# Router and first expert passes of a streaming encoder layer: the written order is rearranged

## What was changed

No work is added or left out but one set of narrow products (`expert_weights(2)`); the rest is order. (1) Part 0's picks are no longer interrupted by a copy, `places(0)` stands inside the last output projection, and `expert_ids(0)` before the logits of tile 3. (2) The one-hot matrix of pass 0 gets a buffer of its own, where the second buffer of `h2` was, so VectorE waits for `h2_out1` before it writes there. (3) `mark_slots(2)` and `expert_ids(2)` move ahead of the gate weights; pass 2 fetches its weights apart, like passes 0 and 1 (`AHEAD` = 3 in the place of 2). (4) `expert_turn(0)` and the first half of `expert_down(0)` move ahead of `expert_up(1)`, the second half behind it; `expert_ids(3)` stands in the middle of `expert_up(1)`. (5) ScalarE copies both halves of `xgT` for pass 1. (6) Gather 0 is told that it reads 384 rows at most. SyncE's lines are split and issue the same loads in the same order.

```diff
@@ -197,6 +197,8 @@
         hidT, _, e2 = sb("expert_hiddenT", [P, 2, FE // P, P], at=e2)
         assert e2 <= e
         last_hot, _, last_hot_end = sb("last_rows_one_hot", [P, NT, P], at=e2)
+        onehot0, _, e2 = sb("first_slot_one_hot", [P, FIRST, P], BF16, at=e2)
+        assert e2 <= e
         lgt, _, e = sb("router_logits", [P, NT, NG + NE], at=e)
...
+
+        def slots_of(q):
+            return onehot0[:, :, :] if q == 0 else onehot[:, q % 2, :, :]
...
-            def expert_down(q):
-                drained(pe, ("hT", q))
+            def expert_down(q, halves=(0, 1)):
                 both = experts_of(q)
-                for e in sorted(set(both)):
-                    s, n = down_home[e]
-                    pe.wait_ge(S(f"down{s}_in"), 16 * n)
-                for hf in range(2):
+                if 0 in halves:
+                    drained(pe, ("hT", q))
+                    for e in sorted(set(both)):
+                        s, n = down_home[e]
+                        pe.wait_ge(S(f"down{s}_in"), 16 * n)
+                for hf in halves:
                     o = fill(("ye", q, hf), 6 + hf)
                     for j in range(FE // P):
                         for e, t in zip(both, TILES):
...
@@ -1026,10 +1032,11 @@
             out_proj_last(0, 4)
             turn_h2(NT - 2, 0)
             turn_h2(NT - 2, 1)
-            out_proj_last(4, 4)
+            out_proj_last(4, 2)
+            places(0, 0, FIRST)
+            out_proj_last(6, 2)
+            expert_ids(0)
             logits(NT - 2)
-            places(0, 0, FIRST)
-            expert_ids(0)
             turn_h2(NT - 1, 0)
             turn_h2(NT - 1, 1)
             logits(NT - 1)
@@ -1037,12 +1044,21 @@
             places(1, FIRST, NT)
             expert_up(0, 0, 2)
             expert_ids(1)
-            expert_up(0, 2, KD)
-            expert_weights(0)
-            expert_weights(1)
+            expert_up(0, 2, 5)
             expert_ids(2)
+            expert_up(0, 5, KD)
             expert_in(1)
-            for q in range(1, PASSES + 1):
+            expert_turn(0)
+            expert_down(0, (0,))
+            for q in range(AHEAD):
+                expert_weights(q)
+            expert_up(1, 0, 4)
+            expert_ids(AHEAD)
+            expert_up(1, 4, KD)
+            expert_ids(AHEAD + 1)
+            expert_in(2)
+            expert_down(0, (1,))
+            for q in range(2, PASSES + 1):
                 if q == PASSES - 1:
                     expert_turn(q - 1)
                     expert_down(q - 1)
@@ -1050,13 +1066,9 @@
                     pe.wait_ge(S("max_count"), 1)
                     fullest = pe.value_load(ri[0:1, 60:61], min_val=0, max_val=TOK)
                     continue
-                if 2 <= q < PASSES:
+                if q < PASSES:
                     expert_ids(q + AHEAD)
-                if q < PASSES:
                     expert_up(q)
-                if q == 1:
-                    expert_ids(AHEAD)
-                    expert_ids(AHEAD + 1)
                 expert_turn(q - 1)
...
             sp.wait_ge(S("v_out"), 16 * NT)
             load_down(LOADS[4])
             filled(sp, last_use[G_WO1])
-            for n in (3, 4, 5):
+            load_gate_up(LOADS[3])
+            for n in (4, 5):
                 load_gate_up(LOADS[n])
             filled(sp, ("lg", NT - 1))
             load_down(LOADS[5])
...
                 drained(pool, ("ids", q))
-                g.indirect_dma_start(out=xg[:, q % 2, :], out_offset=None, in_=h2_d,
+                rows = FIRST * P if q == 0 else TOK
+                g.indirect_dma_start(out=xg[:, q % 2, :], out_offset=None, in_=h2_d[0:rows, :],
                                      in_offset=bass.IndirectOffsetOnAxis(ap=ri[:, 16 + q:17 + q].bitcast(U32), axis=0),
-                                     bounds_check=TOK - 1, oob_is_err=False).then_inc(S(f"xg{q % 2}_in"), 16)
+                                     bounds_check=rows - 1, oob_is_err=False).then_inc(S(f"xg{q % 2}_in"), 16)
 
...
-            for hf in range(2):
-                full(act, ("xgT", 0, hf))
-                free(a(xgT[:, 0, 4 * hf:4 * hf + 4, :], bank[hf][:, :].rearrange("p (k c) -> p k c", k=4), ACT.Copy), ("xgT", 0, hf))
+            def place_all_x(q):
+                for hf in range(2):
+                    full(act, ("xgT", q, hf))
+                    free(a(xgT[:, q, 4 * hf:4 * hf + 4, :], bank[hf][:, :].rearrange("p (k c) -> p k c", k=4), ACT.Copy),
+                         ("xgT", q, hf))
+
+            place_all_x(0)
...
-            for q in range(PASSES + 1):
+            silu(0)
+            place_all_x(1)
+            place_hidden(0)
+            place_y(0)
+            silu(1)
+            place_x(2)
+            for q in range(2, PASSES + 1):
...
-                if q >= 2:
-                    filled(dve, ("ids", q - 2) if q >= 4 else ("weights", q - 2))
+                if q >= AHEAD:
+                    filled(dve, ("ids", q - 2) if q >= AHEAD + 2 else ("weights", q - 2))
                 t = FIRST if q == 0 else NT
                 for e, at, rows in segments(q):
                     n = rows.stop - rows.start
-                    ins = v.tensor_tensor(onehot[:, q % 2, 0:t, rows], slot_f[:, at:at + n].unsqueeze(1).broadcast_to([P, t, n]),
+                    ins = v.tensor_tensor(slots_of(q)[:, :, rows], slot_f[:, at:at + n].unsqueeze(1).broadcast_to([P, t, n]),
                                           place_e[:, 0:t, e:e + 1].broadcast_to([P, t, n]), ALU.is_equal)
                 ins.then_inc(S("slot_one_hot"), 1)
...
@@ -2344,16 +2368,17 @@
 
             norm2(NT - 2)
             first_picks(0, FIRST)
+            second_picks(0, FIRST)
             h2_half(NT - 2)
-            second_picks(0, FIRST)
+            places(0, 0, FIRST)
+            dve.wait_ge(S("h2_out1"), 16 * (NT // 2))
+            mark_slots(0)
             residual_last()
-            take_logits(NT - 2)
-            places(0, 0, FIRST)
+            slot_tokens(0)
             dve.wait_ge(S("norm2_sq"), NT)
             mean(A_SSQ + NT - 1, A_MS + NT - 1, 1, DEC, D, "norm2_mean")
-            mark_slots(0)
+            take_logits(NT - 2)
             scale2(NT - 1)
-            slot_tokens(0)
             h2_half(NT - 1)
             shifts()
             take_logits(NT - 1)
@@ -2367,6 +2392,7 @@
             link(v.tensor_tensor(R("DIF"), R("DIF"), R("HOT")[:, :, 0:NG], ALU.mult))
             slot_tokens(1)
             v.tensor_reduce(R("VE"), R("DIF"), AX.X, ALU.add).then_inc(S("router_sub"), 1)
+            mark_slots(2)
             dve.wait_ge(S("router_exp"), 2)
             VE, VS, VD, VW1, VW2 = (R(name) for name in ("VE", "VS", "VD", "VW1", "VW2"))
             link(v.tensor_reduce(VS, R("SUB"), AX.X, ALU.add))
@@ -2374,6 +2400,7 @@
             link(v.tensor_tensor(VD, VD, VS, ALU.mult))
             link(v.reciprocal(VW1, VD))
             link(v.tensor_tensor(VW2, VW1, VE, ALU.mult))
+            slot_tokens(2)
             part = [tokw[:, :, 3 + k:3 + 3 * NE:3] for k in range(3)]
             v.tensor_tensor(R("GATE"), R("A1"), VW1.broadcast_to([P, NT, NE]), ALU.mult)
             link(v.tensor_tensor(R("TMP"), R("A2"), VW2.broadcast_to([P, NT, NE]), ALU.mult))
@@ -2383,15 +2410,6 @@
             link(v.tensor_copy(part[1], R("PART")))
             link(v.tensor_tensor(R("PART"), R("PART"), part[1], ALU.subtract))
             v.tensor_copy(part[2], R("PART")).then_inc(S("token_weights"), 1)
-            slot_weights(0)
-            mark_slots(2)
-            slot_weights(1)
-            slot_tokens(2)
-            mark_slots(AHEAD)
-
-            drained(dve, ("pos", 1))
-            link(v.tensor_reduce(col(A_MAX), R("REST")[:, 0, :], AX.X, ALU.max))
-            v.tensor_copy(ri[:, 60:61], col(A_MAX)).then_inc(S("max_count"), 1)
 
             def hide(q):
                 if not 0 <= q < PASSES:
@@ -2413,28 +2431,38 @@
...
-            for q in range(PASSES + 1):
+            hide(0)
+            for q in range(AHEAD):
+                slot_weights(q)
+            mark_slots(AHEAD)
+            drained(dve, ("pos", 1))
+            link(v.tensor_reduce(col(A_MAX), R("REST")[:, 0, :], AX.X, ALU.max))
+            v.tensor_copy(ri[:, 60:61], col(A_MAX)).then_inc(S("max_count"), 1)
+            slot_tokens(AHEAD)
+            mark_slots(AHEAD + 1)
+            slot_tokens(AHEAD + 1)
+            mark_slots(AHEAD + 2)
+            hide(1)
+            place_x2(2)
+            place_y(0)
+            for q in range(2, PASSES + 1):
                 if q == PASSES - 1:
                     place_y(q - 1)
                     hide(q)
                     continue
-                if q == 0:
-                    hide(0)
-                    place_x2(1)
                 slot_tokens(q + AHEAD)
                 mark_slots(q + AHEAD + 1)
                 if q == PASSES - 2:
                     last_rows()
-                if q > 0:
-                    hide(q)
```

(5 more changed lines are left out.)

12 lines of the change are left out of this document (6 added, 6 removed).

## What the kernel has to compute

```python
xp = xp + mo                                   # mixers' output projection, residual
xp = xp + hier_moe(rms_norm(xp, norm2_w[i]), *moe_w)

def hier_moe(h, w_rg, b_rg, w_re, b_re, w_gate, w_up, w_down):
    lg = hf @ w_rg + b_rg                      # 4 groups
    g_idx = argmax(lg);  p_grp = softmax(lg)[g_idx]
    le = (hf @ w_re + b_re)[..., g_idx, :]     # 4 experts of that group
    top_v, top_i = lax.top_k(le, 2)
    w_sel = softmax(top_v) * p_grp
    gate = ...                                 # w_sel at the two experts picked, of 16
    hid = silu(h @ w_gate[e]) * (h @ w_up[e])  # 1024 -> 256, for every expert e
    hid = hid * gate
    return sum over e of hid @ w_down[e]       # 256 -> 1024
```

## Where the time went without the edit

| | us |
|---|---|
| three runs | 585.84, 584.69, 582.48 (median 584.69) |
| profiled execution | 585.58 |
| its span | 583.8 |
| TensorE busy | 538.0 (92%) |
| VectorE, ScalarE, GpSimd busy | 270.3, 163.1, 99.7 |
| mean granted TensorE clock | 0.965 |

### Its profile

One profiled execution on the slowest core, in us unless ns is written; L12 is line 12 of the kernel. 1 busy time (PEld: TensorE's weight loads), 2 busy tenths in 40 slices (PEclk: granted clock), 3 DMA queues, 4 the chain that ended last, 5 costly groups with the idle time before them and its releaser, 6 DMA issues.

```text
span 583.8 us, 8734 instructions
## 1 busy us (share of the span) xinstructions
PE 538.0 (92%) x3215; PEld 298.6 (51%) x3215; DVE 270.3 (46%) x814; ACT 163.1 (28%) x439; POOL 99.7 (17%) x133
## 2 busy tenths in 40 slices
PE   3999999989999999999999999975779999999982
PEld 2877765547787866445555555543233333333320
DVE  2332565777677645345355555364433322221127
ACT  5312254334232221134443443211111112111213
POOL 4000003333333221000000000110112322212113
PEclk9999999999999999999999998985779999999997
DMA  9924023004003001662472111959169999998364
GB/s 303 379 48 145 0 79 138 0 2 145 1 2 144 2 2 57 213 228 72 173 260 74 51 59 55 358 186 418 49 207 286 370 394 366 368 377 300 59 183 169
DMA packets 38319, 98.10 MB, mean 168 GB/s; under 512 B 8703, under 2 KB 10930, under 8 KB 38246
## 3 DMA queue, kind: packets, MB, share of 16 engines
q1 hardware_dynamic: 30392, 78.25, 36.7%
q0 software_dynamic: 3984, 11.48, 7.7%
q10 hardware_dynamic: 3902, 7.82, 3.6%
HBM read 84.99 MB, written 16.55 MB: 174 GB/s over the span
## 4 chain that ended last, share of the span: by engine, by line
PE 88%; issue 4%; DVE 3%; DMA 2%; ACT 1%; POOL 1%; SPq 0%; DVEq 0%; POOLq 0%; ACTq 0%
PE bank L1000 15%; PE bank L600 11%; PE bank L892 10%; PE bank L493 8%; PE bank L1022 8%; PE bank L615 5%; PE bank L586 5%; PE bank L689 3%; PE bank L508 3%; PE bank L837 2%; PE bank L856 2%; PE bank L982 2%; PE bank L820 2%; PE bank L499 1%; DMA expert_x<-h_rows,router_index 1%
## 5 line engine op out<-in xcount | busy, mean ns | idle before, releaser
L1000 PE MATMUL bank<-gate_up,expert_xT 128*32 128x512 f32 x384 | 81.7, 616 | 0.0
L1000 PE MATMUL bank<-weight_ring,expert_xT 128*32 128x512 f32 x384 | 74.7, 616 | 2.1 <-issue 2.1
L600 PE MATMUL bank<-hT,weight_ring 128*128 128x288 f32 x256 | 70.5, 412 | 0.0
L892 PE MATMUL bank<-weight_ring,mixT 128*128 128x512 f32 x128 | 61.7, 617 | 0.0
L600 PEld LDWEIGHTS bank<-hT,weight_ring 128*128 128x128 f32 x256 | 46.9, 190 | 12.0 <-issue 1.5
L1284 POOL TENSOR_TENSOR small<-small 128x1 f32<-128x1 f32 (+5 forms) x25 | 20.2, 808 | 184.0 <-DVE small L1836 183.8
L493 PE MATMUL bank<-hT,weight_ring 128*128 128x288 f32 x192 | 47.3, 407 | 0.6 <-ACT gla_v L1466 0.6
L1022 PE MATMUL bank<-down,expert_hiddenT 128*32 128x512 f32 x312 | 45.2, 612 | 0.9 <-ACT expert_hiddenT L1763 0.9
L493 PEld LDWEIGHTS bank<-hT,weight_ring 128*128 128x128 f32 x192 | 36.2, 190 | 10.9 <-issue 1.1
L1000 PEld LDWEIGHTS bank<-weight_ring,expert_xT 128*32 128x32 f32 x384 | 19.4, 113 | 35.0 <-issue 34.8
L892 PEld LDWEIGHTS bank<-weight_ring,mixT 128*128 128x128 f32 x128 | 23.0, 194 | 22.3 <-issue 21.8
(11 more groups left out here) (351 smaller groups left out, 853.1 us busy)
## 6 DMA issues: line engine op xcount, KB each, us to landing
down<-in_exp_w_down SPq DMA_DIRECT2D x13, 1024.0 KB, 17.6
weight_ring<-in_w_in SPq DMA_DIRECT2D x5, 2048.0 KB, 8.7
gate_up<-in_exp_w_gate SPq DMA_DIRECT2D x16, 512.0 KB, 10.5
gate_up<-in_exp_w_up SPq DMA_DIRECT2D x16, 512.0 KB, 11.8
weight_ring<-in_exp_w_gate SPq DMA_DIRECT2D x16, 512.0 KB, 11.1
weight_ring<-in_exp_w_up SPq DMA_DIRECT2D x16, 512.0 KB, 12.4
weight_ring<-in_w_out SPq DMA_DIRECT2D x2, 2048.0 KB, 7.9
down_ring<-in_exp_w_down SPq DMA_DIRECT2D x3, 1024.0 KB, 17.3
```

The lines of the kernel that those rows point to most:

```text
L600: last = mm(o[:, 0:HALF], w[:, k, j * P:(j + 1) * P], hT[:, k, half], start=(k == 0), stop=(k == KD - 1))
L892: last = mm(bank[3][0:ROWS[i], 0:512], mixT[:, k, T0[i]:T0[i] + ROWS[i]], ring(G_WO0 + hf, 512)[:, k, :], start=(k == 0), stop=(k == KD - 1))
L1000: last = mm(o[t, :], xgT[:, q % 2, k, t], w[:, k], start=(k == 0), stop=(k == KD - 1))
```

## Measured

Change in run time: -1.5%.

The changed kernel takes 575.76 us (median of 4 runs, 574.47 to 576.17); the kernel before takes 584.76 on the same chip. The ratio is 0.985, with a 95% interval of 0.981 to 0.988. The forecast was 576.3.

The account below looks back on a forecast made before the run. TensorE was taken as the bound almost everywhere, losing time to waits and a low clock before expert_up(2). Gains of 1.75 (gather 0), 3.85 (waits) and 2.8 (clock) made 8.4 us, hence 576.3 us; 8-in-10 range 572.5 to 580.8.

Parts of the forecast that it names:

- the fall of the clock: First pass: TensorE drops to the lower clock once more, at about 413 to 416 us, costing 2.6 us.
- Gather 0: Router: gather 0 starts at 390.7 instead of 392.44 and its transfer again takes 8.1 us; 1.75 us gained.
- Waits: TensorE after pass 0's first product: four new waits totalling 2.75 us replace 6.61 us; 3.85 us gained.
- The sum by that page: Total gain if the uncovered table switch before pass 0's silu cost up to 1.4 us more: 7.0 instead of 8.4.
- Clock: First passes: 5.4 us lost to the lower clock, less 2.6 for one remaining fall; 2.8 us gained.
- no fall: Rival, first pass: waits are spread enough that the clock holds; 11 us gained, 573.7 us; chance 0.17.
- The wait for the store of h: Router: VectorE waits for h2's second buffer to be stored before writing the new one-hot; costed at nothing, 0.5 us cover.
- Reloads: Later passes: the tightest down matrix has 9.6 us to spare and still arrives in time; costs nothing.
- the rival of missed reloads: Later passes, from expert_down(10): weights land over 9.6 us later; a miss of 13 us would make 588; chance 0.03.
- The late gather: Rival, before expert_in(1): gather 1 overlaps the loads and lands 3.4 us later than taken; 579.7 us; chance 0.16.

Follow-up runs that it names:

- gather before root: Changed kernel with GpSimd's inverse root of the last tile's norm moved behind the issue of gather 0; 574.58 us, ratio 0.984.
- turn late: Changed kernel with expert_turn(0) and both halves of expert_down(0) back behind expert_up(1); 575.31 us, ratio 0.986.
- loads behind gather: Changed kernel with the fifth and sixth experts' gate and up weights loaded only when gather 0 has landed; 578.63 us, ratio 0.990.
- copies on ScalarE: Kernel before with one edit: ScalarE, not VectorE, also copies the second half of xgT for pass 1; 580.85 us, ratio 0.995.
- first pass alone: Changed kernel with the router back in its old order and the first pass in the new one; 576.09 us, ratio 0.987.

## Looking back

### Why the prediction was right, step by step

The forecast of 576.3 lies 0.5 us from the median. Its sum was made from the profiled executions, and there 8.4 us were forecast and 10.0 came (585.58 to 575.54), 0.4 of them from ahead of the change; `expert_up(2)` started at 428.84 where 430.6 was forecast. One step failed, the fall of the clock, and two misses on gather 0 cancelled; so the close hit is partly luck.

**Gather 0: 1.75 us forecast, 1.51 measured, by two misses that cancel.** It was issued at 389.46, 1.2 us sooner than forecast: GpSimd's root began at 388.50 and not at about 388.9, it took 0.55 us and not 1.00, and the gather followed 0.41 us behind it and not 0.9. But the transfer took 9.20 us, not 8.13. So an issue 2.98 us sooner gave a landing 1.90 sooner. GpSimd and VectorE in the changed kernel:

```profile
388.50 0.55 POOL L1297 TENSOR_TENSOR small<-small 64x1 f32<-64x1 f32 x1 [10.55 <-DVE small L1860]
389.46 1.98 POOL L1374 DMA_INDIRECT expert_x<-h_rows,router_index  x1 [0.41 <-issue]
```

```profile
389.15 1.27 DVE L2198 SCALAR_TENSOR_TENSOR h<-x,small,norm_b 64x1024 f32<-64x1024 f32 x1 [0.64 <-DVE router_logits L2271]
```

The indirect instruction took 1.98 us instead of 1.14, 0.84 us more, and the transfer was 1.07 longer; its first packet came 5.2 us behind the issue instead of 4.3. That the one makes the other is likely but not shown: in gather before root the instruction took 1.14 us again, the first packet came after 4.6 us, and the transfer still took 8.96. The forecast placed it right behind the root without looking at what VectorE does there.

**Waits: 3.85 forecast, 4.34 measured.** Each of the four was named: 0.75, 0.6, 0.8 and 0.6 forecast, 0.74, 0.43, 0.47 and 0.63 measured. Of the 0.50 us by which the middle two came out shorter, 0.12 are the copies of `xgT`, 1.08 us together and not 2 x 0.60. There is no wait before `expert_ids(2)`, `(3)` or `(4)`, as forecast.

The Trainium skill, page "ScalarE: Activation LUTs", section "What ACT_TABLE_LOAD costs", would add a drain of 1.38 us to the load. The trace disagrees again: the load runs from 411.29 for 1.28 us and the silu starts at 412.58. The sum by that page, 7.0 us, was too low.

**Clock: 2.8 forecast, 3.9 measured; this step was wrong.** "I expect it to fall once more, at about 413 to 416" failed: no fall came in either profile of the changed kernel, so the 2.6 us set aside for it were not paid. That part of the rival "no fall" was right, but its 11 us were not reached. The pieces of the chain, before and after:

```profile
403.47 3.10 PE bank L1000 x16
...
431.82 1.71 PE bank L982 x8
```

```profile
401.56 3.57 PE bank L1005 x16
...
414.39 1.92 PE bank L1028 x16
...
425.55 1.09 PE bank L987 x8
426.65 1.85 PE bank L1028 x16
```

`expert_up(1)` gives 9.76 - 7.14 = 2.62 us, `expert_down(0)` 5.14 - 1.92 - 1.85 = 1.37, and the turns 0.66 + 1.71 - 0.44 - 1.09 = 0.84, together 4.83 where 5.4 were counted. `expert_up(0)` takes 0.64 back (3.57 + 2.71 + 2.75 against 3.10 + 5.29): its low stretch lasts to 405.1, 3.6 us behind its first product, where before it lasted 2.55 us (405.95 against 403.40). The forecast had no term for that. The rest down to 3.92, 0.27 us, is left for the third set of `expert_weights` and the hand-overs. What keeps the clock up is not settled. The waits behind `expert_up(0)` were 2.27 us in the changed kernel, 1.50 + 0.79 + 0.62 in gather before root and 0.59 + 0.94, then 1.20 behind `expert_up(1)`, in turn late, all without a fall; 3.92 us in loads behind gather brought one, and so did 1.46 + 0.78 in copies on ScalarE, which is no more than in the changed kernel. The sum alone does not decide.

**The wait for the store of h: nothing forecast, nothing measured.** The store issued at 379.31 landed 2.6 us later, and VectorE's one-hot ran at 384.39, right behind the places.

**Reloads: nothing forecast, nothing measured.** The tightest down matrix, the answer to the earlier trace rows, by the sync queue's timeline, the DMA view and the chain:

```profile
511.65 1.69 SPq L1128 DMA_DIRECT2D down<-in_exp_w_down  x1
```

```profile
down<-in_exp_w_down SPq DMA_DIRECT2D x1, 1024.0 KB, 20.1
```

```profile
537.86 3.64 PE bank L1028 x32
```

It landed at 531.7 and was used at 537.9: 6.1 us to spare, of 9.6 before. The use moved by 10.2 us and the issue by 4.7; the forecast had counted on no earlier issue at all, so the rival of missed reloads was far off.

**The late gather** did not happen in the changed kernel (0.74 us), and loads behind gather shows that its price was no invention: 3.92 us of wait, a fall, and 2.9 us more than the changed kernel's first median. The Trainium skill, page "DMA: Bandwidth & Descriptors", section "Queues, rings and completion order", has each engine take turns between the queues, which gave an estimate of 4.4 us for a gather under load; 9.20 and 7.59 us were measured, and the DMA views show a wait before the first packet rather than a halved rate (5.2 us in the changed kernel, and 4.2 of the 7.59 for gather 1 in loads behind gather).

### What to carry to other kernels

When a small transfer on the critical path runs into a burst, look in the DMA view for its first packet: time without any is waiting, not bandwidth, and holding back loads that nobody needs yet gained about 2 us here, where issuing the small one 0.8 us sooner gained nothing that could be told. When a reordering fills a wait with work, undo the filling alone: here the product that was moved up was worth nothing that could be told, while one copy given to an idle engine was worth 2.7 us in the kernel before. A clock that falls behind waits is a term with two values; price it as a rival of its own, not as a mean.

### What the runs showed of the hardware

GpSimd's indirect instruction of gather 0 took 1.14 us in the four kernels in which VectorE's scaling of the last tile (64x1024, two tiles read) was not running (before, first pass alone, copies on ScalarE, gather before root), and 1.96 to 1.98 in the changed kernel and the six others, where it was issued inside that scaling. Gather before root shows the short one, with the gather issued ahead of the scaling:

```profile
387.95 1.14 POOL L1375 DMA_INDIRECT expert_x<-h_rows,router_index  x1 [10.71 <-DVE router_index L2362]
```

In the changed kernel 0.96 us of the scaling were left when it started. The Trainium skill, page "SBUF — State Buffer", section "SBUF: two separate sides", says that a VectorE operation with two inputs in SBUF and a GpSimd operation that reads SBUF exclude each other for a whole instruction; the traces agree, with 0.84 us more where 0.96 were left.
